# Hybrid attention and ConvFFN layer: rounded halves for the loss sum, a sixth ring slot, x2 ahead of the last sums

### What does this kernel compute?

```python
mod = einsum('bd,de->be', silu(c), ada_w) + ada_b        # D = 1024, six vectors of 1024
shift1, scale1, gate1, shift2, scale2, gate2 = split(mod, 6)
h = rmsnorm(x, norm1_g) * (1 + scale1) + shift1
u, q, k, v = split(h @ w_in, ...)                        # pooling mixer on u, 8 heads of 64 on q, k, v
# stick-breaking attention, strictly causal
z = q k^T / 8
log_1m = where(causal, log_sigmoid(-z), 0)
later = reverse_cumsum(log_1m) - log_1m
a = exp(where(causal, log_sigmoid(z) + later, -inf));  o = a @ v
x = x + gate1 * (concat(y_pool, rmsnorm(o)) @ w_out)
h2 = rmsnorm(x, norm2_g) * (1 + scale2) + shift2
up = causal_depthwise_conv(h2 @ w_up)                    # 2 x 2816 channels, width 3
x = x + gate2 * ((silu(gate) * val) @ w_down)
```

### Which lines change?

The loss is split into two float32r halves, `loss_hi` (ScalarE) and `loss_lo` (VectorE), and the triangle product becomes two products with a rounded copy of the triangle. Slot 7 of the slabs joins the ring from column chunk 20 on, so that it has six slots. The sums are spread over the steps anew, with five behind the last step in place of four. x2 is computed ahead of the last two sums and of the gain from them. One query mixing, one row norm and one x split change places before the steps, and two loads change places in the stream.

```diff
-SUMS_IN = tuple(... ((19, 21), (21, 23), (23, 25), (25, 27), (27, 29), (29, 30), (30, 31), (31, 32), (32, 36)))
-LAST_SUMS = range(36, 40)
+SUMS_IN = tuple(... ((19, 20), (20, 21), (21, 22), (22, 24), (24, 26), (26, 27), (27, 29), (29, 31), (31, 35)))
+LAST_SUMS = (range(35, 38), range(38, 40))
+FIRST_OF_MORE = 20
...
-    s += ... [("xr", 2), ("u", 0), ("xr", 3), ("u", 1), ("xr", 4), ("x", 5), ("u", 2), ("u", 3)]
+    s += ... [("xr", 2), ("xr", 3), ("u", 0), ("xr", 4), ("u", 1), ("x", 5), ("u", 2), ("u", 3)]
...
+MORE_SLOTS = (7,)
...
+        c_one_at = take(4 * D // SPREAD)
+        c_one, tri_r = at("c_one", [P, D // SPREAD], F32, c_one_at), at("tri_r", [P, P], F32R, c_one_at)
...
+        loss_hi, loss_lo = half_z("loss_hi", 11, F32R), half_z("loss_lo", 12, F32R)
...
             else:
-                j = n_ring % RING0
-                n_ring += 1
+                if chunk == ("ada", FIRST_OF_MORE):
+                    oldest = [S_SLOT + j for j in MORE_SLOTS] + oldest
+                j = oldest.pop(0)
+                oldest.append(j)
...
+            def loss_high(t):
+                for g in range(NU):
+                    act.wait_ge(s_loss, NU * t + g + 1)
+                    if t:
+                        act.wait_ge(s_e, NU * (t - 1) + g + 1)
+                    a_.activation(loss_hi[:, uc(g)], loss[:, uc(g)], ACT.Identity).then_inc(s_losshi, 1)
...
+            act.wait_ge(s_avg, 16)
+            a_.activation(tri_r[:, :], tri, ACT.Identity).then_inc(s_tri, 1)
             row_rstd(2)
...
             query_squares()
+            row_rstd(4)
             query_rstd()
+            x_high(5)
             key_cols(0)
-            row_rstd(4)
-            x_high(5)
             for t in range(STEPS):
                 softlog(t)
                 if t + 1 < NB:
                     key_cols(t + 1)
+                loss_high(t)
...
+            def loss_low(t):
+                for g in range(NU):
+                    dve.wait_ge(s_losshi, NU * t + g + 1)
+                    if t:
+                        dve.wait_ge(s_e, NU * (t - 1) + g + 1)
+                    v_.tensor_tensor(loss_lo[:, uc(g)], loss[:, uc(g)], loss_hi[:, uc(g)].bitcast(F32),
+                                     ALU.subtract).then_inc(s_losslo, 1)
...
-            for n in range(2):
-                mixed_queries(n)
+            mixed_queries(0)
             key_rows(4)
             x_low(5)
+            mixed_queries(1)
...
                 losses(t)
                 if t < CARRIES:
                     later_sums(t)
+                loss_low(t)
...
-            for n in LAST_SUMS:
+            for n in LAST_SUMS[0]:
+                ada_sum(n)
+            dve.wait_ge(s_mod, 2)
+            for m in range(KT):
+                ...
+                v_.scalar_tensor_tensor(out=runs(x2T[...]), in0=runs(proj_ps(m)), ...).then_inc(s_x2, 1)
...
+            for n in LAST_SUMS[1]:
                 ada_sum(n)
             dve.wait_ge(s_adasum, 5 * KT)
             chained(add_bias(SCALE2))
             v_.scalar_tensor_tensor(out=gain[:, KT:2 * KT], ...).then_inc(s_mod, 1)
             dve.wait_ge(s_mod, 3)
-            for m in range(KT):
-                ...
-                v_.scalar_tensor_tensor(out=runs(x2T[...]), in0=runs(proj_ps(m)), ...).then_inc(s_x2, 1)
...
             def exponents(t):
                 for g in range(NU):
-                    pe.wait_ge(s_loss, NU * t + g + 1)
-                    mm = add(zps(t, g), tri, loss[:, uc(g)])
+                    pe.wait_ge(s_losslo, NU * t + g + 1)
+                    if t == 0:
+                        pe.wait_ge(s_tri, 1)
+                    add(zps(t, g), tri_r[:, :], loss_hi[:, uc(g)])
+                    mm = add(zps(t, g), tri_r[:, :], loss_lo[:, uc(g)])
```

More of the change, by code:

```diff
@@ L72 @@
 SUMS_AHEAD = range(16, 19)
-SUMS_IN = tuple(tuple(range(a, b)) for a, b in ((19, 21), (21, 23), (23, 25), (25, 27), (27, 29), (29, 30), (30, 31), (31, 32), (32, 36)))
-LAST_SUMS = range(36, 40)
+SUMS_IN = tuple(tuple(range(a, b)) for a, b in ((19, 20), (20, 21), (21, 22), (22, 24), (24, 26), (26, 27), (27, 29), (29, 31), (31, 35)))
+LAST_SUMS = (range(35, 38), range(38, 40))
+FIRST_OF_MORE = 20
 ADA_FIRST = (0, 1, 2, 3, 4, 8, 5, 9, 6, 10, 7, 11, 12, 13, 14, 15)
@@ L115, in weight_stream @@
     s += [("x", 4), ("ada", 12), ("xr", 0), ("ada", 13), ("xo", 0), ("ada", 14), ("xr", 1), ("ada", 15)]
-    s += [("q", j) for j in range(KT // 2)] + [("xr", 2), ("u", 0), ("xr", 3), ("u", 1), ("xr", 4), ("x", 5), ("u", 2), ("u", 3)]
+    s += [("q", j) for j in range(KT // 2)] + [("xr", 2), ("xr", 3), ("u", 0), ("xr", 4), ("u", 1), ("x", 5), ("u", 2), ("u", 3)]
     s += [("ada", 16), ("ada", 17), ("ada", 18), ("x", 6), ("xr", 5), ("ada", 19), ("ada", 20), ("x", 7), ("xr", 6), ("ada", 21), ("ada", 22), ("xr", 7)]
@@ L168, in hybrid_layer @@
         c_act, c_row, head_sb = new("c_act", [P, KT]), new("c_row", [P, D]), new("head", [P, HEAD_END])
-        c_one = new("c_one", [P, D // SPREAD])
+        c_one_at = take(4 * D // SPREAD)
+        c_one, tri_r = at("c_one", [P, D // SPREAD], F32, c_one_at), at("tri_r", [P, P], F32R, c_one_at)
         mod_sum = new("mod_sum", [P, 5 * KT])
@@ L296, in hybrid_layer @@
                                            sem("loss_ready"))
+        s_losshi, s_losslo, s_tri = sem("loss_hi_ready"), sem("loss_lo_ready"), sem("rounded_triangle_ready")
         s_laterhi, s_laterlo = sem("later_hi_ready"), sem("later_lo_ready")
@@ L314, in hybrid_layer @@
         slot_of, fill_of, prev_in = {}, {}, {}
-        fills, holder, n_ring = [int(j >= S_SLOT) for j in range(len(ring))], {}, 0
+        fills, holder, oldest = [int(j >= S_SLOT) for j in range(len(ring))], {}, list(range(RING0))
         for chunk in STREAM + TILES:
@@ L324, in hybrid_layer @@
                 m = TILES.index(chunk) % (RING0 + 2 * PART)
-                j = RING0 + m if m < PART else (n_ring + m - PART) % RING0 if m < PART + RING0 else m
+                j = RING0 + m if m < PART else [j for j in oldest if j < RING0][m - PART] if m < PART + RING0 else m
             else:
-                j = n_ring % RING0
-                n_ring += 1
+                if chunk == ("ada", FIRST_OF_MORE):
+                    oldest = [S_SLOT + j for j in MORE_SLOTS] + oldest
+                j = oldest.pop(0)
+                oldest.append(j)
             slot_of[chunk], prev_in[chunk] = j, holder.get(j)
@@ L925, in losses @@
                     if t:
-                        dve.wait_ge(s_e, NU * (t - 1) + g + 1)
+                        dve.wait_ge(s_losslo, NU * (t - 1) + g + 1)
+                    if 0 < t <= CARRIES:
+                        dve.wait_ge(s_later, NU * (t - 1) + g + 1)
                     v_.scalar_tensor_tensor(out=loss[:, uc(g)], in0=zps(t, g), scalar=0.0, in1=soft[:, uc(g)],
                                             op0=ALU.max, op1=ALU.add).then_inc(s_loss, 1)
+            def loss_low(t):
[5 more added lines that the diff above has]
+                                     ALU.subtract).then_inc(s_losslo, 1)
             def later_sums(t):
@@ L1130, in shifted @@
                                         op0=ALU.add, op1=ALU.mult).then_inc(s_h2, 1)
+            for n in LAST_SUMS[1]:
+                ada_sum(n)
+            dve.wait_ge(s_adasum, 5 * KT)
+            chained(add_bias(SCALE2))
+            v_.scalar_tensor_tensor(out=gain[:, KT:2 * KT], in0=modc[:, KT * SCALE2:KT * SCALE2 + KT], scalar=1.0,
+                                    in1=c_("n2"), op0=ALU.add, op1=ALU.mult).then_inc(s_mod, 1)
+            dve.wait_ge(s_mod, 3)
             dve.wait_ge(s_rstd2, 2)
```

### What did one profiled run look like?

One profiled execution on the slowest core, in us unless ns is written; L12 is line 12 of the kernel. 1 busy time (PEld: TensorE's weight loads), 2 busy tenths in 40 slices (PEclk: granted clock), 3 DMA queues, 4 the chain that ended last, 5 costly groups with the idle time before them and its releaser, 6 DMA issues.

```text
span 300.0 us, 5238 instructions; the slowest of 8 cores (294.6 to 300.0 us)
## 1 busy us (share of the span) xinstructions
PE 278.9 (93%) x1890; PEld 247.1 (82%) x1890; DVE 224.0 (75%) x415; ACT 148.0 (49%) x342; POOL 67.9 (23%) x48
## 2 busy tenths in 40 slices
PE   1599899999999899999999969999999999999993
PEld 0478678788997678888789969999999999999992
DVE  2567699895689998779857465898987978756574
ACT  4433324658675898656353224555353535344440
POOL 1024465520000000000000000390936639000001
PEclk9999999999999999999999989999999999999998
DMA  5999999999965835399959999999999999999402
GB/s 138 333 321 321 343 315 327 330 334 328 346 205 170 290 73 218 142 321 306 352 184 302 311 343 332 350 342 308 322 333 335 342 335 308 328 331 333 171 0 71
DMA packets 24801, 83.95 MB, mean 280 GB/s; under 512 B 2884, under 2 KB 3912, under 8 KB 24776
## 3 DMA queue, kind: packets, MB, share of 16 engines
q1 hardware_dynamic: 24488, 83.08, 83.6%
q10 hardware_dynamic: 288, 0.53, 0.7%
HBM read 83.08 MB, written 0.52 MB: 279 GB/s over the span
## 4 chain that ended last, share of the span: by engine, by line
PE 58%; DMA 19%; DVE 12%; ACT 5%; SPq 3%; issue 3%; DVEq 0%; ACTq 0%
PE ps L1226 26%; DMA ring<-w 14%; PE ps L1485 10%; PE ps L1204 6%; DMA x_own<-xo 5%; DVE ring L840 4%; PE ps L1242 3%; PE ps L1243 3%; PE ps L1244 3%; PE ps L1330 2%; PE ps L1495 1%; PE ps L1452 1%; DVE x_lo L863 1%; ACT attn L704 1%; SPq L446 1%
## 5 line engine op out<-in xcount | busy, mean ns | idle before, releaser
L840 DVE SCALAR_TENSOR_TENSOR ring<-ring,c_row 128x1024 f32<-128x1024 f32 x40 | 48.0, 1220 | 16.9 <-DMA ring<-w 16.8
L1242 PE MATMUL ps<-w_hi,x_hi 128*128 128x512 f32 x120 | 48.8, 407 | 1.3 <-DVE w_lo L852 1.2
L1243 PE MATMUL ps<-w_lo,x_hi 128*128 128x512 f32 x120 | 46.9, 390 | 0.0
L1244 PE MATMUL ps<-w_hi,x_lo 128*128 128x512 f32 x120 | 46.8, 390 | 0.0
L524 POOL TENSOR_TENSOR key_slot<-key_slot,c_act 128x1024 f32<-128x1024 f32 x4 | 9.2, 2310 | 134.3 <-DMA key_slot<-w 134.3
L799 ACT ACTIVATE cgate<-ps,params 128x128 f32<-128x128 f32 x22 | 10.1, 458 | 47.2 <-PE ps L1226 44.3
L1226 PEld LDWEIGHTS ps<-h,value_slot 128*128 128x128 f32 x272 | 31.7, 190 | 0.5
L1226 PE MATMUL ps<-h,value_slot 128*128 128x132 f32 x272 | 32.1, 276 | 0.0
L1149 DVE SCALAR_TENSOR_TENSOR cgate<-ps,params,cgate 128x128 f32<-128x128 f32 x44 | 15.4, 350 | 18.2 <-ACT cgate L799 17.4
L1242 PEld LDWEIGHTS ps<-w_hi,x_hi 128*128 128x128 f32 x120 | 22.5, 188 | 7.3 <-DVE w_lo L852 2.4
L1244 PEld LDWEIGHTS ps<-w_hi,x_lo 128*128 128x128 f32 x120 | 22.5, 188 | 5.0
(11 more groups left out here) (174 smaller groups left out, 564.2 us busy)
## 6 DMA issues: line engine op xcount, KB each, us to landing
ring<-w SPq DMA_DIRECT2D x57, 512.0 KB, 13.3
key_slot<-w SPq DMA_DIRECT2D x32, 512.0 KB, 17.8
value_slot<-w SPq DMA_DIRECT2D x32, 512.0 KB, 18.3
ring<-xr SPq DMA_DIRECT2D x8, 512.0 KB, 13.2
w_slab<-w SPq DMA_DIRECT2D x8, 512.0 KB, 12.8
w_raw<-w SPq DMA_DIRECT2D x7, 512.0 KB, 14.1
xj<-xj SPq DMA_DIRECT2D x8, 256.0 KB, 13.0
x_raw<-xb SPq DMA_DIRECT2D x4, 512.0 KB, 12.3
```

Of the source, the lines that this page charges most:

```text
L840: v_.scalar_tensor_tensor(out=src, in0=src, scalar=1.0, in1=c_row[:, :], op0=ALU.mult, op1=ALU.mult, accum_out=mod_sum[:, n:n + 1]).then_i ...
L1242: t_.matmul(dst, hi, w_hi[:, k, :], start=(k == 0), stop=False)
L1243: t_.matmul(dst, hi, w_lo[:, k, :], start=False, stop=False)
L1244: return t_.matmul(dst, lo, w_hi[:, k, :], start=False, stop=(k == KT - 1))
```

### What were the times without the change?

| | us |
|---|---|
| time, median of 3 runs (lowest, highest) | 299.56 (299.48, 317.83) |
| the profiled execution, its own time | 301.79 |
| its span on the slowest core | 300.0 |
| spans of the 8 cores | 294.6 to 300.0 |
| TensorE busy (matmul) | 278.9 (93%) |
| VectorE busy | 224.0 (75%) |
| ScalarE busy | 148.0 (49%) |

### What was predicted before the run?

TensorE's order of work was taken to bound the attention steps up to the output projection, then the last modulation column. 299.6 + 2 (later projection) - 3.5 (early x2) = 298.1 us; predicted 298.0 us, range 295.0 to 301.0.

### Did it help?

The kernel now needs 9.3% more time.

| | before | after |
|---|---|---|
| time, median of 4 runs each (us) | 299.69 | 326.75 (325.97 to 327.81) |
| ratio, 95% interval | | 1.093 (1.087 to 1.099) |
| spans of the 8 cores, profiled executions (us) | 294.6 to 300.0 | 300.1 to 324.1 |
| mean granted TensorE clock of the cores | 0.990 to 0.998 | 0.913 to 0.994 |

Forecast was 298.0 us; the kernel became 9% slower. Two things are in the number. In all of these executions of the changed kernel some pairs of neighbouring cores ran the feed-forward part at 0.81 of TensorE's clock; of the kernel before, three timings of four are near 299.6 us and one is 317.83. The change costs less where the clock doesn't fall to 0.81: in a later job the one execution of it without such a fall took 308.9 us against a median of 299.75 us of the kernel before, 3.1% more.

The account below looks back on a forecast made before the run.

Parts of the forecast that it names:

- The feed-forward part after it is unchanged.: Feed-forward part, behind the first product with h2: claimed to stay as it was, so no term in the sum.
- The projection ends about 2 us later: End of the output projection behind the attention steps: claimed about 2 us later, from less TensorE work and new waiting.
- 3.2 us of TensorE work saved: Triangle products in the attention steps: 0.44 us in float32 against 0.26 us for two rounded, about 3.2 us over 18 halves.
- 5 us of new waiting: TensorE in steps 0, 1, 2 and 6, without slack: first triangle product about 1.5 us later, estimated 5 us of waiting.
- The sixth slot is mostly offset; the last column no earlier than before.: Last modulation column: one sum fewer done at each stage, last loads released by the same step, so no gain expected.
- Some 3.5 us come off: Between last sum and first h2 product: x2 ahead of the last two sums, 8.0 us down to about 4.5 us.
- The other side, about 306 us: Rival: loss chain stalls every step by 1.5 us, 13 us less 3.2 and 3.5; chance 0.05 slower by over 2%.

### Why was the prediction wrong?

**The main cause of the measured time.** In the measured 27 us about 18 are the clock. Pairs of cores ran the feed-forward part at 0.81 of 2.4 GHz instead of 1.00, and the slowest core sets the time. A tile took 5.91 us there and 4.99 at full clock; cores of the changed kernel averaged 321.1 us with the fall and 303.2 without it on the same chip. It is partly the change's doing and partly the chip's: on one chip the clock fell in 12 of 24 pairs of neighbouring cores with the change, 8 of 24 without its split of the loss, 1 of 48 in the kernel before; on another the kernel before fell in 10 of 28, on a third in 0 of 60. The rest is what the change costs where no core falls to 0.81, 7 to 9 us: 303.2 us per core against 295.8, and 308.9 against 299.75 us for the slowest core. Two things make it up: the split of the loss, 5.7 us alone, and the sixth slot with the new order of sums and loads, 6.2 us alone, of which the early x2 gives some 4 us back. In both, a part is TensorE at 0.50 of its clock (1.2 GHz) behind stretches of waiting: for 4.7 us per core inside the attention steps with the whole change, and for 3.0 to 6.7 us on every core ahead of the feed-forward part with slot and order alone.

**"The feed-forward part after it is unchanged."** The prediction put the change of the feed-forward part at nothing. This is the step that failed most. Its instructions are unchanged and its time is not: 18 us came from it. I took the clock row of the kernel before, nearly all 9s, as a property of the code, with one execution of 317.83 us in the table against that. The Trainium skill, TensorE: Matmul & The Clock Gate, Seeing it yourself, tells of a peak-current limiter that takes a whole die to 13/16 of the clock once three of its cores run dense matmuls. The level agrees, 0.81; the extent does not: with cores 2 and 3 at 0.919 and 0.914, cores 0 and 1 of the same die kept 0.982 and 0.996 under the same work, so here it is pairs (two neighbouring cores), and 60 of 60 pairs of the kernel before on one chip never fell.

**"The projection ends about 2 us later" (3.2 us of TensorE work saved, 5 us of new waiting).** Both terms were near, and a third was left out. A half step went from 0.70 to 0.57 us. In the traces, as means of eight cores, TensorE's idle time up to the end of the attention steps went from 2.9 to 7.7 us, 4.8 more, and the cheaper products saved about 3.5 us (an estimate: with the split alone the steps ended 2.1 us earlier than with the same waiting and the old float32 product, in spite of 3.8 us more at 0.50). Left out was the clock inside the steps: behind the longer waits it was 0.50 for 4.7 us per core, which costs about half of that, and in the kernel before never. So the steps ended 4.4 us later (168.8 against 164.4), and the products on x2's squares began 5.4 us later (180.5 against 175.1), where 2 were forecast. In the span the split alone cost 5.7 us, and the same waiting with the old product 6.2: most of what the products save is gone again by the end, about half of it to the clock, and where the remainder goes isn't resolved. The sign of this term was right, its size less than half of what came.

**"The sixth slot is mostly offset; the last column no earlier than before."** The release steps were counted right for the last four columns and not for those ahead of them. With slot and order alone the kernel took 306.87 us, ratio 1.023 (1.019 to 1.028), 6.2 us more per core: column 35 waits for a sum of step 7 in place of one of step 6, four tile loads stand behind it, the DMA engines sink to 54% busy at 150 to 160 us (78% in the kernel before, on the same core), and the last column's sum starts at 177.3 us as the mean of eight cores in place of 172.2. The term was put at nothing and came to 5 us there. While TensorE waits for that column its clock goes to 0.50, for 3.0 to 6.7 us on every core. That column 35 alone makes the delay is read from the order of the loads and wasn't tested by a run.

**"Some 3.5 us come off" for the early x2.** Alone it took 298.81 against 299.66 us, ratio 0.997 (0.993 to 1.001). The 8.0 us between the last sum and the first h2 product were read on core 7, the slowest, whose last column came at 175.17, and they hold 3.0 us at 0.50 of the clock that no other core has. Four other cores had no such wait and began the feed-forward part at 177.8 us already, and for them the two sums now stand between x2 and h2. With slot and order in place, where every core waits for columns, the same move gave back some 4 us (306.87 to 302.93 us, on two chips with equal times before). In the whole change the gain is spent on a loss made by the slot and the order.

**The other side, about 306 us, by stalls of 1.5 us in every step.** The time without fallen pairs, 308.9 us, lies near it, and that is chance: the stalls added 4.8 us, not 13, and the clock at 0.50, the slot and the order brought the rest.

**What stays open.** Why the change makes the fall to 0.81 likelier wasn't found. The split isn't needed for it (14 of 16 pairs fell without it, where the kernel before had 10 of 28), and it is not the longer wait alone (4 of 20, where the kernel before had 10 of 28), and not idle time ahead of the dense part alone (1 of 20). Early x2 alone and the sixth slot with its order alone were tried only on a chip on which the kernel before never fell (2 of 44, 0 of 20), so their part on a chip that is prone to it isn't known, nor is what the two do together. Beside the first measurement the cores of the kernel before are listed for one execution only, with no pair fallen, and one timing of four, 317.83 us, is as long as those with a fallen pair elsewhere; so its share there isn't known either.

### What carries over to other kernels?

- On all eight cores, read span and clock of every core in every execution before explaining a difference. A median over two levels of the clock can say 9% where the code costs 3%, and it can hide a part as well: with the longer wait alone the medians were 322.57 against 318.47 us, 1.3%, where cores without the fall took 301.9 against 295.7, 2.1%.
- Price a new wait twice: once as idle time and once for the clock behind it. In the steps 4.8 us of new idle time came with 4.7 us at half clock, about 2.3 us more. Together they were twice what the cheaper products saved.
- What is saved in the middle must reach the end of the path: about 3.5 us less TensorE work in the steps were 0.5 us in the span.
- A deeper ring is worth nothing if the work that frees its slots moves later with it; follow each load in a queue kept in order, since one late release holds up everything behind it. And read the end of the path on several cores: the slowest core's wait may be absent on half of them.

### What did the runs show of the hardware?

- The lower clock comes to two neighbouring cores in the same 2 us although they began the dense part 4 us apart (184.03 and 188.32 us, drop at 196 to 198 on both, each counted from its own start), and stays to the end of TensorE's work, over 120 us. In all 12 fallen pairs that were traced the two cores fell within 1 us of each other.
- Chips differ: the same kernel before had 10 of 28, 0 of 60 and 1 of 48 pairs fallen on three of them, with equal spans at full clock (295.7, 296.1 and 295.8 us).
- A stretch half idle (5.33 of 10 us busy at 170 to 180 us, all of the idle time in one piece) was followed by the granted clock at 0.50 (1.2 GHz) for some 6 us, and a group of 16 products took 3.89 us that takes 2.07 at 1.00; after it the clock returned to 1.00. Inside the steps, behind 1.11 us of work in 4 us, it was 0.50 for 3.4 us; behind 3.01 us of work in the same 4 us, in the kernel before, it stayed at 1.00.
- A float32r product of 264 columns follows the one before it in 0.12 us; the float32 product of the same shape took 0.70 - 2 x 0.13 = 0.44 us.
